# Input projection's first column tile: a root per row tile, products between the first transposes, second third of the rows scaled by GpSimd

### What is the reference?

```python
def rmsnorm(x, g):
    xf = x.astype(jnp.float32)
    y = xf * lax.rsqrt(jnp.mean(xf * xf, axis=-1, keepdims=True) + EPS)
    return (y * g.astype(jnp.float32)).astype(x.dtype)
...
    xn = rmsnorm(x, lw['norm_mix_g'])
    (qkv_raw, z, a, b, sq, sk, sv, sc_b, sc_c, sc_h) = split_cols(xn @ lw['w_in'], IN_SIZES)
```

### What was edited?

The root of each tile of the first third is taken right after its square, and VectorE inverts and scales that tile alone. Only the first four transposes of the first third stand ahead of the products; the other four stand each before one of its first four products. The inverse of the second third is taken by VectorE at its fifth slice, one slice earlier than before, and GpSimd scales the three tiles, ahead of the masks and of the second weight tile's split. The last third is scaled by VectorE as before. Two of ScalarE's squares and one of VectorE's come one slice or two earlier.

```diff
--- before.py
+++ after.py
@@ -280,8 +280,9 @@
 class InputNorm(NormParts):
 
 
-    ON_SCALAR, ON_VECTOR = {1: 3, 4: 5, 8: 6, 10: 8}, {1: 4, 9: 7}
+    ON_SCALAR, ON_VECTOR = {0: 3, 2: 5, 8: 6, 10: 8}, {0: 4, 9: 7}
     SCALE_AT = KD // 2 + 1
+    SINGLE = NormParts.GROUP - 1
 
     def __init__(self, nc, C, ph, src, hi, lo, xn, banks, squares, junk, landed, ready):
         super().__init__(nc, C, ph, "nx", src, C.h_sums, V_MIX, hi, lo, xn, banks)
@@ -304,26 +305,45 @@
         self.nc.vector.scalar_tensor_tensor(self.junk, self.src[:, t, :], 1.0, self.src[:, t, :], ALU.mult, ALU.mult,
                                             accum_out=self.sums[:, t:t + 1]).then_inc(self.summed_dve, 1)
 
-    def lengths(self, act, g):
-        ts = slice(g * self.GROUP, (g + 1) * self.GROUP)
-        act.wait_ge(self.summed, self.count)
-        if g:
-            act.wait_ge(self.summed_dve, g)
+    def roots(self, ts):
         self.nc.scalar.activation(self.root[:, ts], self.sums[:, ts], ACT.Sqrt, scale=1.0 / D, bias=self.C.eps[:, 0:1]
                                   ).then_inc(self.rooted, 1)
 
-    def scale(self, dve, g):
+    def lengths(self, act, g):
+        act.wait_ge(self.summed, self.count)
+        act.wait_ge(self.summed_dve, g)
+        self.roots(slice(g * self.GROUP, (g + 1) * self.GROUP))
+
+    def scale_first(self, dve):
+        for t in range(self.GROUP):
+            dve.wait_ge(self.rooted, t + 1)
+            self.nc.vector.reciprocal(self.inv[:, t:t + 1], self.root[:, t:t + 1]).then_inc(self.inverted, 1)
+            dve.wait_ge(self.inverted, t + 1)
+            self.nc.vector.tensor_scalar(self.xn[:, 0, t, :], self.src[:, t, :], self.inv[:, t:t + 1], None, ALU.mult
+                                         ).then_inc(self.scaled, 1)
+
+    def inverse(self, dve, g):
         ts = slice(g * self.GROUP, (g + 1) * self.GROUP)
-        dve.wait_ge(self.rooted, g + 1)
+        dve.wait_ge(self.rooted, self.SINGLE + g + 1)
         self.nc.vector.reciprocal(self.inv[:, ts], self.root[:, ts]).then_inc(self.inverted, 1)
-        dve.wait_ge(self.inverted, g + 1)
-        super().scale(dve, g)
+
+    def scale_second(self, pool):
+        pool.wait_ge(self.inverted, self.SINGLE + 2)
+        for j in range(self.GROUP):
+            t = self.GROUP + j
+            self.nc.gpsimd.tensor_scalar(self.xn[:, 1, j, :], self.src[:, t, :], self.inv[:, t:t + 1], None, ALU.mult
+                                         ).then_inc(self.scaled, 1)
+
+    def scale_third(self, dve):
+        dve.wait_ge(self.inverted, self.SINGLE + 3)
+        self.scale(dve, 2)
 
     def on_scalar(self, act):
         act.wait_ge(self.ready, 1)
         for t in range(self.GROUP):
             self.square(act, t)
-        self.lengths(act, 0)
+            act.wait_ge(self.summed, self.count)
+            self.roots(slice(t, t + 1))
         act.wait_ge(self.vec_copied, 1)
         for i in range(NP * KD):
             self.high_part(act, i)
@@ -334,18 +354,27 @@
                     self.lengths(act, t // self.GROUP)
 
     def on_vector(self, dve, copy_old):
-        self.scale(dve, 0)
+        self.scale_first(dve)
         for i in range(NP * KD):
             if i % KD == KD // 2 and i // KD:
                 copy_old(i // KD - 1)
-            if i % KD == self.SCALE_AT and i // KD + 1 < NP:
-                self.scale(dve, i // KD + 1)
+            if i == KD // 2:
+                self.inverse(dve, 1)
+            if i == KD + self.SCALE_AT:
+                self.inverse(dve, 2)
+                self.scale_third(dve)
             self.low_part(dve, i)
             t = self.ON_VECTOR.get(i)
             if t is not None:
                 self.square_dve(dve, t)
 
+    def first_third(self, pe):
+        for i in range(self.RING):
+            self.turn(pe, i)
+
     def before_product(self, pe, p, k):
+        if p == 0 and k + self.RING < KD:
+            self.turn(pe, k + self.RING)
         i = KD * p + k + KD - self.SCALE_AT
         if KD <= i < NP * KD:
             self.turn(pe, i)
@@ -1128,6 +1157,7 @@
             same_block(nc, step, C.ident[:], C.ones, 0)
             pool.sem_inc(ready, 1)
             weights.split_halves(nc, pool, half_high, half_split)
+            norm.scale_second(pool)
             masks(nc, C, R.mask_blocks, pool, mask_step)
             weights.split_first(nc, pool, 1)
             for pad in range(14):
```

### Where does the old version spend its time?

The page is one execution under the profiler, slowest core; times in us unless marked ns, Lnnn a source line. Parts: engine busy times, 40 slices in busy tenths (PEclk is TensorE's granted clock), DMA queues, the critical chain, the costliest instruction groups (busy, mean ns, idle before and its releaser), DMA issues. The chain is left out here.

```text
span 1912.4 us, 27957 instructions
## 1 busy us (share of the span) xinstructions
PE 1833.1 (96%) x10428; PEld 1680.0 (88%) x10428; DVE 1173.8 (61%) x1375; ACT 782.2 (41%) x1491; POOL 744.9 (39%) x654
## 2 busy tenths in 40 slices
PE   6999999989979999999998998999999999999999
PEld 5989889989967787998887887999999999988787
DVE  5234645855665633423325248887888878699985
ACT  5015663325665432311124235444444444444432
POOL 4001211015454340211114206766666666547643
PEclk9999999999989999999999998999999999999999
DMA  6122111232244230113421112222222222496454
GB/s 167 47 57 60 35 35 47 84 110 83 67 134 169 100 124 23 45 67 138 160 88 56 62 60 87 69 69 71 77 70 78 69 69 69 158 345 214 156 171 147
DMA packets 159034, 188.07 MB, mean 98 GB/s; under 512 B 13809, under 2 KB 112730, under 8 KB 158520
## 3 DMA queue, kind: packets, MB, share of 16 engines
q1 hardware_dynamic: 158024, 186.55, 30.0%
q0 software_dynamic: 896, 0.19, 0.1%
q10 hardware_dynamic: 16, 0.00, 0.0%
HBM read 151.64 MB, written 35.07 MB: 98 GB/s over the span
## 5 line engine op out<-in xcount | busy, mean ns | idle before, releaser
L3641 PE MATMUL ffn_banks<-h_parts,up_hi 128*128 128x384 f32 x1920 | 491.6, 337 | 9.5 <-ACT ffn_part_sums L3809 3.5
L3641 PEld LDWEIGHTS ffn_banks<-h_parts,up_hi 128*128 128x128 f32 x1920 | 348.5, 189 | 11.4 <-issue 5.9
L3641 PE MATMUL ffn_banks<-h_parts,up_lo 128*128 128x384 f32 x960 | 322.7, 336 | 0.0
L4041 POOL TENSOR_TENSOR up_lo<-up_raw,up_hi 128x512 fp32r<-128x512 f32 x174 | 255.1, 1481 | 133.6 <-ACT up_hi L3803 133.6
L965 PE MATMUL proj_banks<-x_hi,in_w_hi 128*128 128x384 f32 (+1 forms) x648 | 223.0, 344 | 0.5 <-DVE x_lo L251 0.5
L965 PE MATMUL proj_banks<-x_hi,in_w_lo 128*128 128x384 f32 (+1 forms) x648 | 217.6, 336 | 0.0
L965 PE MATMUL proj_banks<-x_lo,in_w_hi 128*128 128x384 f32 (+1 forms) x648 | 217.4, 335 | 0.0
L3641 PEld LDWEIGHTS ffn_banks<-h_parts,up_lo 128*128 128x128 f32 x960 | 181.6, 189 | 0.0
L4092 POOL TENSOR_TENSOR h_parts<-down_cells,h_parts 128x512 fp32r<-128x512 f32 x69 | 110.1, 1601 | 91.5 <-ACT h_parts L3876 91.5
L3762 PE MATMUL ffn_banks<-h_parts,up_hi 128*128 128x512 f32 x352 | 138.4, 393 | 3.6 <-DVE h L4309 2.3
L3765 PE MATMUL ffn_banks<-h_parts,up_lo 128*128 128x512 f32 x352 | 137.2, 390 | 0.0
(11 more groups left out here) (524 smaller groups left out, 3893.2 us busy)
## 6 DMA issues: line engine op xcount, KB each, us to landing
up_raw<-in_w_up SPq DMA_DIRECT2D x44, 512.0 KB, 3.9
down_cells<-in_w_down SPq DMA_DIRECT2D x58, 256.0 KB, 5.8
up_raw<-ffn_gated_rows SPq DMA_DIRECT2D x44, 320.0 KB, 5.1
ffn_gated_rows<-h SPq DMA_DIRECT2D x22, 576.0 KB, 2.8
in_w_raw<-in_w_in SPq DMA_DIRECT2D x24, 512.0 KB, 3.8
up_raw<-ffn_gated_rows SPq DMA_DIRECT2D x44, 256.0 KB, 3.4
mem_k_one<-in_cache_mem_k SPq DMA_DIRECT2D x8, 1024.0 KB, 5.1
spill<-mixT SPq DMA_DIRECT2D x10, 576.0 KB, 3.8
```

The costliest lines, as they stand in the source:

```text
L3641: ins = nc.tensor.matmul(banks[:, bank, 0:TC], wt[:, j, k, :], parts[:, q, x, k, :], start=(fresh and n == 1), stop=(n == last), skip_grou ...
L4041: nc.gpsimd.tensor_tensor(w_lo[:, j], weights.full(j), w_hi[:, j].bitcast(F32), ALU.subtract).then_inc(weights.split[j], 1)
```

### How fast was the old version?

| what | us |
|---|---|
| time, median of three runs | 1916.57 |
| time, lowest and highest | 1915.12, 1917.58 |
| span of the profiled execution | 1912.4 |
| TensorE busy in the span | 1833.1 (96%) |
| VectorE, ScalarE, GpSimd busy | 1173.8, 782.2, 744.9 |
| TensorE busy from 12 to 20 us | 5.51 |
| TensorE busy from 20 to 28 us | 7.33 |
| TensorE busy from 28 to 36 us | 6.11 |
| TensorE busy from 36 to 46 us | 10.00 |

### Did it help?

The edit hardly moved the run time (+0.49%).

| kernel | median us | lowest to highest | span of the profiled execution |
|---|---|---|---|
| before | 1915.84 | 1914.21 to 1917.58 | 1912.4 us |
| changed | 1926.05 | 1923.49 to 1929.12 | 1927.5 us |

The change made the kernel slower: the ratio is 1.0049, with a 95% interval from 1.0036 to 1.0063, so 7 to 12 us by the interval and 10.2 us by the medians. The profiled execution of the changed kernel is the one of 1929.12 us, the slowest of its four, 3.1 us above their median.

The account below looks back on a forecast made before the run. The prediction took TensorE's waits for normalised rows in the first column tile as the bound: second third 2.9 us later, 1.5 us returning, so 1916.6 + 1.4 = 1918.0 us, between 1914.4 and 1921.0 us.

Parts of the forecast that it names:

- The price: First column tile: second third's transposes 2.9 us later, 1.5 us of it returning, so 1.4 us carried to the end.
- The first transposes start 2.8 us earlier, near 10.8 us: Start of first column tile: with a root per tile, two row tiles are scaled before 9.6 us.
- GpSimd scales 1,024 columns in 2.7 us: Second third's scaling: estimated from GpSimd's 4.05 us for 1,152 columns, less 1.0 us beside a VectorE instruction.
- the strongest way to a faster kernel: GpSimd scales at its cast's rate, 1.04 us for 1,024 columns: 1914.0 us; faster by over 0.2% had chance 0.06.
- The inverse is there at 17.2 us, so the second third starts at 25.5 us: Second third: inverse follows squares of tiles 3 to 5; three scalings end at 25.4 us; transposes before at 22.58 us.
- GpSimd's subtraction, the end of the second weight tile's split, leaves VectorE's square of tile 7 because it now comes after the masks, and the last third is late by 1.4 us only: Before last third: square takes 1.2 us instead of 3.33 us; transposes start at 35.3 us against 33.88 us.
- The return: Between second and last third: 1.5 us of the 2.9 us delay regained through the shorter square of tile 7.
- Behind the last third TensorE is busy without a gap, so the delay is carried unchanged: From the last third's transposes on: 1.4 us carried to the kernel's end, giving 1918.0 us.

### Why was the prediction wrong?

The main cause of the slower time is the scaling of the second third on GpSimd. Put alone into the kernel before, it made 1926.61 us of 1916.66 us; with VectorE scaling that third again and the rest of the change kept, the kernel took 1913.58 us, a ratio of 0.9986 to the kernel before (0.9976 to 0.9995). The mechanism had been foreseen, three scalings on GpSimd that come later than VectorE's. The price had been put at 2.9 us at the second third, of which 1.5 us would return, so 1.4 us; it was 9.65 us in the first column tile of the profiled execution and 10.2 us by the medians.

- *The first transposes start 2.8 us earlier, near 10.8 us.* Right: 10.60 us instead of 13.63 us. With VectorE scaling the second third, this gain, the earlier squares and a shorter square of tile 7 (1.66 us instead of 3.33 us) carried through: the column tile ended 3.5 us earlier. The runs don't part the three.
- *GpSimd scales 1,024 columns in 2.7 us.* Right in size: 2.84 us each, 8.49 us for three, where VectorE took 2.15 us for the same three once they were given back to it. The estimate came from one instruction of the same operation elsewhere in the trace, with the part in which it stood beside a VectorE instruction taken off; the cast of 1,024 columns in 1.04 us would have led astray, and the strongest way to a faster kernel rested on it. The Trainium skill, "GPSIMD Engine Reference", section "Engine selection", has one-input element-wise work on GpSimd at roughly line rate. The cast's 1.04 us fits that; the scaling by a per-partition factor, 2.84 us for the same 1,024 columns, doesn't, and the measurement decides.
- *The inverse is there at 17.2 us, so the second third starts at 25.5 us.* In the profiled execution the inverse was taken at 19.65 us and the second third started at 28.46 us, 2.5 and 3.0 us late. The square of tile 5 had been moved forward, ahead of the arrival of its rows; ScalarE waited 2.98 us for them, until 17.14 us, and its copies of the first third's slices from the fourth on waited behind that square. The arrival differs between executions with the same start (14.49, 14.74 and 15.30 us in the runs with extra matmuls, with the split moved and with VectorE's scaling put back), and where it was early the inverse came at 17.0 and 17.3 us and the second third at 26.5 and 26.1 us. So this step holds within 1 us where the rows come early; the forecast took the squares' places in the queue and not the arrival that bounds them.
- *GpSimd's subtraction, the end of the second weight tile's split, leaves VectorE's square of tile 7 because it now comes after the masks, and the last third is late by 1.4 us only.* The square did get short, 1.33 us instead of 3.33 us. But the subtraction stood behind the masks before the change too; what put it off, from 25.71 to 38.05 us, was the scaling of 8.49 us ahead of the masks and the 4.77 us in which GpSimd waited for its inverse. The return failed: there the subtraction stood beside VectorE's last scaling, which took 4.34 us instead of 2.08 us. With the subtraction moved out of its way the scaling took 2.10 us. The Trainium skill, "SBUF — State Buffer", section "SBUF: two separate sides", says that VectorE's faster forms and GpSimd hold a shared port in turn, each for a whole instruction. The trace agrees: 4.34 us is the 2.10 us of the scaling alone and 2.24 us more beside a subtraction of 2.68 us, nearly all of it in the one tile that began while the subtraction ran.
- *Behind the last third TensorE is busy without a gap, so the delay is carried unchanged.* This step failed by the most: the forecast had no term for TensorE's clock. From the last third on TensorE was busy, but at first at half its clock, and so it had been behind the second third's start. After the waits of 5.79 us and 2.79 us the granted clock was 0.50, and the stretches of three products took 4.80 and 4.43 us instead of 2.97 and 2.96 us: 3.3 us in all. With TensorE kept busy by extra matmuls in those waits, the clock stayed at 1.00 and the same stretches took 2.66 us each; that run's time, 1922.72 us, doesn't price the clock by itself, because its rows also came earlier and the extra matmuls held TensorE.

So the sum failed at three sizes, which make up the 8.2 us between 1.4 and 9.65 us: 5.88 us for the second third's later start instead of 2.9 us, 3.3 us of clock instead of none, and no return of 1.5 us, since the longer last scaling took back what the shorter square gave (+0.41 us over that stretch). The run with GpSimd's scaling alone has the same three parts, 5.1, 3.2 and 0.6 us, with the squares at their old places. The range, drawn round one wait, was too narrow for a wait that drags two more things behind it.

### What carries over to other kernels?

Work moved to an idle engine is priced by that engine's own rate for that very form, and by where its later work then falls: a long GpSimd instruction that is put off doesn't vanish, it meets whatever VectorE does at the later time. A wait of TensorE of several microseconds costs more than its length when the granted clock falls in it. And work that is moved ahead in an in-order queue should be held against the arrival of its data: here ScalarE's square, moved ahead, waited 2.98 us for its rows in one execution. The rest of the change, with its earlier start, was a gain of 3.1 us by the medians once the slow scaling was left out.

### What did the runs show of the hardware?

- GpSimd's scaling of 128x1024 f32 by a per-partition factor took 2.84 us (2.839 to 2.850), its cast of the same size 1.04 us; VectorE's scaling took 0.75 us each in the first third.
- The granted clock went to 0.50 in waits of 5.8 to 7 us and, in two runs, in or behind waits of 2.7, 2.8 and 3.0 us; with VectorE scaling the second third, where the longest wait behind the first products was 1.99 us, it stayed at 1.00. How long it then stays differs: in the changed kernel it was back at 1.00 in the stretch of 34 to 36 us, with TensorE at work since 28.46 us; with the split ahead of the masks it was 0.50 until the stretch of 38 to 40 us, with TensorE at work since 26.08 us.
- The column of the granted clock doesn't show every slow stretch: in the changed kernel the first product's matmuls (13.71 to 14.82 us) followed each other at 0.32 us, as those at 0.50 do from 29.48 us on, while the column reads 1.00; later, at 1.00, they follow at 0.17 us.
- One transfer at the start of the kernel, the 512 KB of row tile 5, was waited for until 14.49, 14.74, 15.30 or 17.14 us in four executions whose queues are the same up to there.
